# Halves of the 32 head weight tiles made ahead, kept in DRAM, and multiplied in three passes

## The chip, the cores and the metric

The kernel runs on one core of a Trainium2 chip. The metric is the time of one launch in device microseconds (us), the median of three runs. One further execution was recorded by the hardware profiler; all rows below are from it.

## The reference

The program is three transformer blocks on one sequence of 512 positions and 1024 channels, in float32. The change touches the projections of the end of the second block and of the third one's recurrent heads:

```
# second block, hybrid_layer: after the attention
term_i = sigmoid(h @ w_gate_i) * (ys[i] @ w_br[i])        # i = 0, 1, 2
ys[2]  = spatial(layernorm(gelu(h @ w_gv))) * gelu(h @ w_u) * silu(h @ w_gz)
x = x + gate * rmsnorm((term_0 + term_1 + term_2) @ w_out)
# third block, recurrent heads (8 heads of 128), hn = norm(x)*(1+scale)+shift
pq, pff, pfb, pi, pg, ... = split(hn @ w_in)
k, log_g = hgrn2_gates(f_logit, lb);  o = gla_chunked(q, k, i, log_g, s0)
```

Each of the eight heads needs four products of the 1024x128 slice of `w_in` with `hn` (1024x512): forward gate, backward gate, query and output gate. These are 32 weight tiles of 128x1024 numbers, 512 KB each.

## The kernel before, in words

**Weight stream.** All weights lie in one DRAM array `weights`, a row of 128x1024 tiles in the order of use. SyncE loads tile t into slot t % 8 of a ring in SBUF; the load of tile t waits until `w_used` says that tile t-8 is done (`load_tiles`, L211). TensorE adds 1 to `w_used` when it has finished a tile.

**Three passes.** A product is mostly made from two rounded parts: w = hi + lo, a = hi + lo, and the sum of hi*hi, hi*lo, lo*hi (`three`, L247 to L251, each pass in the type fp32r). GpSimd makes the two parts of a weight tile (`halve_tiles`, L226): L239 writes the rounded copy to one of three buffers, L241 subtracts it and leaves the rest in the ring slot. Because there are three buffers for the high part, GpSimd can be three tiles ahead of TensorE and no more. `tile_columns` (L253) then multiplies a tile with all 8 row blocks of the activations: 24 matmuls of 128x512.

**The stage behind the second attention.** `hybrid_jobs` lists 66 jobs, one weight tile each, in the order g1 (8), br0 (8), br1 (8), gv (8), u (8), gz (8), g2 (2), br2 (8), o (8). TensorE works through the list. Banks 0 to 3 of PSUM take turns for the single tiles, so that a job needs the bank that the job four places ahead of it used. ScalarE goes through the same list in order: for every job it waits until the tile is used and reads the bank with its activation function (L1703 for gv, L1718 for u, L1728 for gz); in the br2 jobs it rounds the merged terms (`high_m`, L1667), in the gz jobs the gated ones (`high_g`, L1671). VectorE follows: `branch` (L1810, L1813) multiplies a bank with its gate and adds it to the sum, `low_m` (L1862) makes the low part of a merged term. The first o job reads all eight merged terms, and waits for the low part of term k ahead of its products for k. In the gz jobs VectorE needs the silu of job g and frees the banks 4 and 5 in turn, into which TensorE's `spatial` products (L1571, L1575) go.

**The recurrent heads.** `recurrent_heads` walks 8 heads in 8 steps each. Per step TensorE makes `scores` (L2179, four 128x128 float32 matmuls) and one half of a projection of the next head (`project_half`, L2155): four plain float32 matmuls of 128x512 on the ring slot itself. In the last head the place of the projections is taken by halves of tiles of the next stage, in three passes (`tail_half`). VectorE makes `fill` (L2434 to L2436), `pick` (L2454) and `diff` (L2419 to L2422) in a step, and at some steps the sums of the next head (L2386), the decayed keys and the chunk states (L2471). Each step's scores wait for that step's `fill`; `pick` waits for the scores of the step before. ScalarE turns the gates of the next head at step 4 (`gates`, L2243, L2244), which frees the bank that TensorE's projection of step 4 needs.

## Time and profile before

| | us |
|---|---|
| median of three runs (3282.91 to 3283.69) | 3283.52 |
| the profiled execution | 3280.5 |
| its span, first to last instruction | 3278.8 |
| PE busy | 3161.3 (96%) |
| POOL busy | 1534.0 (47%) |
| DVE busy | 1630.6 (50%) |
| ACT busy | 1064.3 (32%) |
| mean granted TensorE clock | 0.989 of full |

PE is TensorE, DVE VectorE, ACT ScalarE, POOL GpSimd, SP SyncE. The matmuls are pipelined: a record lasts longer than the distance to the next one, so a pace is read from the starts. The weight loads `ring<-in_weights` are 535 of 512 KB, with a median of 3.3 us from issue to landing. The stage behind the second attention lies at about 1655 to 2035 us of the span, the heads at 2178 to 2556 us.

### The profile page before, as it was taken

Reading aid. Unit: us, or ns where it says so; the run is one execution under the profiler, and the core shown is the slowest. Engines: PE = TensorE matmul, PEld = TensorE weight load, DVE = VectorE, ACT = ScalarE, POOL = GpSimd, SP = SyncE. Lnnn points to the kernel's source line nnn. Section 1 sums busy time; section 2 is a strip of 40 time slices with the busy share of each in tenths; the row PEclk is TensorE's granted clock in tenths of the full one; section 3 lists DMA queues with packets and bytes.
Section 4 is the critical chain, followed back from the end, with each engine's and each line's share of the span. In section 5 each row is a group of like instructions: output and inputs, shape, how many; then the busy total and the mean of one; then the engine's idle time right before and its main releaser. Section 6 shows DMA issues by size and latency. Waiting matters only on the chain. (4 is left out here: it accounts for less than half of the span.)

```text
span 3278.8 us, 40501 instructions
## 1 busy us (share of the span) xinstructions
PE 3161.3 (96%) x14890; PEld 2434.6 (74%) x14890; DVE 1630.6 (50%) x2754; ACT 1064.3 (32%) x2039; POOL 1534.0 (47%) x875
## 2 busy tenths in 40 slices
PE   8999999999998999999999999899999999989998
PEld 7887897777765877777778777765556876868886
DVE  4761103433444054544531454427888897657731
ACT  2110202333334244444420123566666201331111
POOL 6665564343332534434456655710001554656664
PEclk9999999999999999999999999999999999999999
DMA  4233321322334322322234222311111221222221
GB/s 162 97 102 116 103 96 65 110 90 85 109 110 170 101 94 84 100 94 84 100 113 136 90 96 90 108 65 46 50 47 52 78 90 65 92 76 97 97 97 58
DMA packets 88471, 304.26 MB, mean 93 GB/s; under 512 B 9714, under 2 KB 11762, under 8 KB 88147
## 3 DMA queue, kind: packets, MB, share of 16 engines
q1 hardware_dynamic: 80352, 286.21, 25.8%
q10 hardware_dynamic: 7234, 12.98, 1.2%
q0 software_dynamic: 688, 2.49, 0.3%
q8 instruction: 119, 1.95, 0.2%
q14 instruction: 78, 0.63, 0.1%
HBM read 293.25 MB, written 5.77 MB: 91 GB/s over the span
## 5 line engine op out<-in xcount | busy, mean ns | idle before, releaser
L249 PE MATMUL psum<-arena_r,arena_r 128*128 128x512 f32 (+1 forms) x3096 | 1222.0, 395 | 40.4 <-DVEq L2848 13.2
L239 POOL TENSOR_SCALAR arena_r<-ring 128x1024 fp32r<-128x1024 f32 x431 | 460.5, 1068 | 1643.2 <-PE psum L251 1128.5
L250 PE MATMUL psum<-arena_r,arena_r 128*128 128x512 f32 (+1 forms) x3096 | 1197.1, 387 | 0.0
L251 PE MATMUL psum<-arena_r,ring_r 128*128 128x512 f32 (+1 forms) x3088 | 1194.3, 387 | 0.0
L241 POOL TENSOR_TENSOR ring_r<-ring,arena_r 128x1024 fp32r<-128x1024 f32 x431 | 1063.3, 2467 | 75.8 <-issue 39.3
L249 PEld LDWEIGHTS psum<-arena_r,arena_r 128*128 128x128 f32 x3096 | 584.7, 189 | 195.7 <-issue 65.2
L250 PEld LDWEIGHTS psum<-arena_r,arena_r 128*128 128x128 f32 x3096 | 585.1, 189 | 117.8 <-issue 4.6
L251 PEld LDWEIGHTS psum<-arena_r,ring_r 128*128 128x128 f32 x3088 | 583.5, 189 | 118.6
L876 DVE SCALAR_TENSOR_TENSOR arena<-arena,con,psum 128x512 f32<-128x512 f32 x64 | 47.8, 747 | 407.6 <-PE psum L801 407.6
L2155 PE MATMUL psum<-arena,ring 128*128 128x512 f32 x512 | 234.8, 603 | 14.4 <-ACT arena L2244 14.3
L2155 PEld LDWEIGHTS psum<-arena,ring 128*128 128x128 f32 x512 | 94.6, 194 | 114.2 <-issue 114.2
L2751 DVE SCALAR_TENSOR_TENSOR psum<-arena,par,psum 128x512 f32<-128x512 f32 x215 | 152.0, 752 | 8.9
L1425 DVE SCALAR_TENSOR_TENSOR arena<-arena,con,psum 128x128 f32<-128x128 f32 (+1 forms) x64 | 35.0, 547 | 223.1 <-PE psum L1275 223.1
L1338 ACT ACTIVATE arena<-arena,small 128x31 f32<-128x31 f32 (+2 forms) x192 | 90.5, 472 | 103.8 <-DVE small L1435 102.2
L931 ACT ACTIVATE arena<-arena,small 128x768 f32<-128x768 f32 x64 | 60.1, 940 | 166.5 <-DVE small L884 166.5
L2179 PEld LDWEIGHTS psum<-arena 128*128 128x128 f32 x512 | 67.9, 195 | 40.1 <-issue 23.0
L2948 DVE SCALAR_TENSOR_TENSOR psum<-arena,par,psum 128x512 f32<-128x512 f32 x132 | 93.3, 752 | 5.5 <-issue 0.4
L2265 ACT ACTIVATE arena<-arena 128x1024 f32<-128x1024 f32 x56 | 59.1, 1057 | 113.6 <-DVEq L2423 112.6
L571 DVE TENSOR_TENSOR arena<-arena 128x527 f32<-128x527 f32 (+3 forms) x40 | 58.0, 1450 | 52.4 <-ACTq L535 42.6
L677 PE MATMUL psum<-arena_r,arena_r 128*128 128x512 f32 x192 | 76.8, 400 | 4.8 <-POOLq L242 4.8
L2179 PE MATMUL psum<-arena 128*128 128x128 f32 x512 | 70.1, 281 | 9.6 <-DVEq L2437 7.3
L1446 DVE TENSOR_SCALAR arena<-arena,small 128x31 f32<-128x31 f32 (+2 forms) x192 | 76.0, 452 | 5.1
(415 smaller groups left out, 3895.1 us busy)
## 6 DMA issues: line engine op xcount, KB each, us to landing
ring<-in_weights SPq DMA_DIRECT2D x535, 512.0 KB, 3.3
gate_store<-arena ACTq DMA_DIRECT2D x14, 256.0 KB, 3.8
arena<-in_x_t SPq DMA_DIRECT2D x8, 256.0 KB, 5.7
arena<-arena ACTq DMA_DIRECT2D x16, 128.0 KB, 3.4
arena<-gate_store ACTq DMA_DIRECT2D x1, 2048.0 KB, 10.8
out_t<-arena SPq DMA_DIRECT2D x8, 256.0 KB, 2.2
arena<-gate_store ACTq DMA_DIRECT2D x1, 1536.0 KB, 7.4
arena<-in_w_ck POOLq DMA_DIRECT2D x1, 1024.0 KB, 10.8
```

Of the source, the lines that this page charges most:

```text
L239: nc.gpsimd.tensor_scalar(hi_part(t), src, 1.0, 1.0, ALU.mult, ALU.mult)
L241: nc.gpsimd.tensor_tensor(lo_part(t), src, hi_part(t).bitcast(F32), ALU.subtract)
L249: nc.tensor.matmul(out, w_hi, a_hi, start=start, stop=False)
L250: nc.tensor.matmul(out, w_hi, a_lo, start=False, stop=False)
L251: return nc.tensor.matmul(out, w_lo, a_hi, start=False, stop=stop)
L677: nc.tensor.matmul(psum[:, b], a_hi, w_hi[:, kk], start=(k == 0), stop=False)
L1338: nc.scalar.activation(score[b][:, lo:hi], score[b][:, lo:hi], ACT.Exp, bias=nmax[b][:, c:c + 1], accum_out=rsum[b][:, c:c + 1])
L1446: last = nc.vector.tensor_scalar(score[b][:, lo:hi], score[b][:, lo:hi], rinv[b][:, c:c + 1], gate, ALU.mult, ALU.mult)
L2155: last = nc.tensor.matmul(psum[:, b], slot(t % RING)[:, k], hn[:, k], start=(k == 0), stop=(k == KT - 1))
L2179: last = nc.tensor.matmul(psum[:, b, chunk(c)], lev[(s + 1) % 3][:, 0, chunk(c)], rhs, start=True, stop=True)
L2751: nc.vector.scalar_tensor_tensor(cv[:, m] if t == last_even else acc[t % 2], u[:, t:t + S], tap_w(t, m), acc[t % 2], ALU.mult, ALU.add)
L2948: nc.vector.scalar_tensor_tensor(out, src, w_t, a, ALU.mult, ALU.add)
```

## The change

1. The 32 head tiles leave their place in the weight stream and are spread over the list of jobs as `("park", j)`, from behind the fifth job to ahead of the third o job: 57 jobs lie between its ends, so that one or two jobs stand between two parks (in seven places only one).
2. A park tile is loaded like any other. ScalarE rounds it into one buffer `park_r` (tiles 60 and 61 of the arena), GpSimd subtracts it in the ring slot, SyncE writes both halves (512 KB each) to a DRAM array `half_store`. ScalarE does this behind its part of the job that stands five places ahead of the park, and waits first until the park before has been written (`parked`). TensorE, in the job behind the park, waits for the write ahead of its last products, and then adds 2 to `w_used`.
3. SyncE loads the tiles up to five places behind the park first, each with its wait on `w_used`, then waits for the subtraction and issues the two writes.
4. The head projections load 64 half tiles instead of 32 tiles, and are made with `three` on them.
5. The layer norm of the gv tiles on VectorE is made in two passes of four instructions instead of three passes, the first of them ahead of the root; ScalarE's root moves from job u 2 to u 1; `ones` and `stats` move to another buffer.

```
+HEAD_TILES = 32
+    for i, job in enumerate(work):
+        done = sum(c == "park" for c, _ in post)
+        if done < min(HEAD_TILES, max(0, i - 3) * HEAD_TILES // (len(work) - 9)):
+            post.append(("park", done))
+        post.append(job)
...
+                i = stored_half(t)
+                if 0 <= i < 2 * HEAD_TILES:
+                    sp.dma_start(lo_part(t).bitcast(F32), half_store[i // 2, i % 2]
+                                 ).then_inc(w_in[t % RING], 16)
...
         def tile_columns(...)
+                if kept is not None and k == KT - 1:
+                    pe.wait_ge(*kept)
-            last.then_inc(w_used, 1)
+            last.then_inc(w_used, 1 if kept is None else 2)
...
+            high_after, before = {}, []
+            for job in post:
+                if job[0] == "park":
+                    high_after.setdefault(before[-5 if len(before) >= 5 else 0], []).append(job[1])
+                else:
+                    before.append(job)
...
             def _(pool):
                 for job in post[NHI:]:
+                    if job[0] == "park":
+                        t = at[job]
+                        pool.wait_ge(park_hi_in, job[1] + 1)
+                        nc.gpsimd.tensor_tensor(lo_part(t), ring[...], park_r.bitcast(F32), ALU.subtract)
+                        pool.drain().then_inc(park_lo_in, 1)
+                        continue
...
             def _(sp):
-                load_tiles(sp, P0 + RING, END + 2 * KT - P0)
+                t = P0 + RING
+                for job in post:
+                    if job[0] == "park":
+                        p, j = at[job], job[1]
+                        load_tiles(sp, t, p + 6 - t)
+                        t = p + 6
+                        sp.wait_ge(park_lo_in, j + 1)
+                        sp.dma_start(half_store[j, 0], park_r.bitcast(F32)).then_inc(parked, 16)
+                        sp.dma_start(half_store[j, 1], lo_part(p).bitcast(F32)).then_inc(parked, 16)
+                load_tiles(sp, t, END + 2 * KT + RING - t)
...
+                def high_park(j):
+                    t = at["park", j]
+                    act.wait_ge(w_in[t % RING], 16 * (t // RING + 1))
+                    if j:
+                        act.wait_ge(parked, 32 * j)
+                    nc.scalar.activation(park_r, ring[...], ACT.Copy).then_inc(park_hi_in, 1)
...
+                for job in post:
+                    if job[0] != "park":
+                        take(job)
+                        for j in high_after.get(job, ()):
+                            high_park(j)
...
                 def project_half(hd, part, half):
-                    t = H0 + 4 * hd + PART[part]
+                    t = H0 + 8 * hd + 2 * PART[part]
...
-                        last = nc.tensor.matmul(psum[:, b], slot(t % RING)[:, k], hn[:, k], start=(k == 0),
-                                                stop=(k == KT - 1))
+                        last = three(psum[:, b], w_hi[:, k], w_lo[:, k], n_hi[k], n_lo[k], k == 0, k == KT - 1)
```

ScalarE at the end of the br2 jobs, before the change: L1667 is `high_m`, for the merged terms 5, 6 and 7, L1692 squares the context, and L1744 and L1745 belong to the o jobs.

```order
L1667 ACTIVATE arena_r_1_113<-arena 128x512
L1667 ACTIVATE arena_r_1_114<-arena 128x512
L1667 ACTIVATE arena_r_1_115<-arena 128x512
L1692 ACTIVATE arena<-arena 128x256 x8
L1744 ACTIVATE arena<-psum 128x512
```

The same place with the change: L1721 is `high_m`, for the terms 2 to 7, and L1731 is `high_park`, here for the parks 30 and 31, of which park 30 stands behind the first o job and park 31 behind the second.

```order
L1721 ACTIVATE arena_r_1_110<-arena 128x512
L1721 ACTIVATE arena_r_1_111<-arena 128x512
L1731 ACTIVATE arena_r_2_14815<-ring 128x1024
L1721 ACTIVATE arena_r_1_112<-arena 128x512
L1731 ACTIVATE arena_r_2_14815<-ring 128x1024
L1721 ACTIVATE arena_r_1_113<-arena 128x512
L1721 ACTIVATE arena_r_1_114<-arena 128x512
L1721 ACTIVATE arena_r_1_115<-arena 128x512
```

The rounding of park 31 has moved in between the terms 4 and 5; it waits for the write of park 30.

GpSimd at the parks 3 to 5 with the change (jobs br0 3 to br0 5): L257 and L259 make the halves of a job's tile, L1685 subtracts a park tile.

```order
L1685 TENSOR_TENSOR ring_r_50<-ring,arena_r_2_14815 128x1024
L257 TENSOR_SCALAR arena_r_2_221<-ring 128x1024
L259 TENSOR_TENSOR ring_r_51<-ring,arena_r_2_221 128x1024
L1685 TENSOR_TENSOR ring_r_52<-ring,arena_r_2_14815 128x1024
L257 TENSOR_SCALAR arena_r_2_209<-ring 128x1024
L259 TENSOR_TENSOR ring_r_53<-ring,arena_r_2_209 128x1024
L257 TENSOR_SCALAR arena_r_2_215<-ring 128x1024
L259 TENSOR_TENSOR ring_r_54<-ring,arena_r_2_215 128x1024
L1685 TENSOR_TENSOR ring_r_55<-ring,arena_r_2_14815 128x1024
```

Before, the pairs of L239 and L241 stood there without anything between them; now the halves of the job behind a park stand behind the park's subtraction.

## Rows read from the trace of the kernel before

**Rows 1.** Busy time by stretch: length, PE, PEld, DVE, ACT, POOL, granted clock, DMA share, GB/s.
```profile
1780.00:1823.00 43.00, 43.00 (x192) 35.61 (x191) 1.62 (x2) 3.35 (x5) 28.44 (x17) 1.00 0.40 135
...
2300.00:2385.00 85.00, 81.25 (x345) 48.60 (x344) 68.38 (x157) 57.55 (x88) 0.00 (x0) 1.00 0.15 50
```
**Rows 2.** Timeline, heads, TensorE: start, duration, engine, line, count [idle before <- releaser].
```profile
2303.66 3.60 PE L2155 MATMUL psum<-arena,ring 128*128 128x512 f32 x8
2307.10 1.05 PE L2179 MATMUL psum<-arena 128*128 128x128 f32 x8
2307.99 3.60 PE L2155 MATMUL psum<-arena,ring 128*128 128x512 f32 x8
...
2323.86 3.67 PE L2155 MATMUL psum<-arena,ring 128*128 128x512 f32 x8 [1.55 <-ACT arena L2244]
...
2332.52 1.16 PE L2179 MATMUL psum<-arena 128*128 128x128 f32 x8 [0.33 <-DVEq L2437]
```
**Rows 3.** Timeline, last head, TensorE with a half tile in three passes.
```profile
2520.05 0.48 PE L249 MATMUL psum<-arena_r,arena_r 128*128 128x512 f32 x1
...
2520.37 0.39 PE L250 MATMUL psum<-arena_r,arena_r 128*128 128x512 f32 x1
...
2522.89 1.05 PE L2179 MATMUL psum<-arena 128*128 128x128 f32 x8
```
**Rows 4.** Timeline, last head, VectorE: the picks of two steps.
```profile
2520.24 0.74 DVE L2454 COPY_PREDICATED arena<-arena,psum 128x512 f32<-128x512 int32 x1 [0.19 <-issue]
...
2524.22 0.74 DVE L2454 COPY_PREDICATED arena<-arena,psum 128x512 f32<-128x512 int32 x1 [0.19 <-issue]
```
**Rows 5.** Timeline, one head, VectorE: picks and the second chunk state.
```profile
2299.80 0.74 DVE L2454 COPY_PREDICATED arena<-arena,psum 128x512 f32<-128x512 int32 x1 [0.18 <-issue]
...
2304.13 0.73 DVE L2454 COPY_PREDICATED arena<-arena,psum 128x512 f32<-128x512 int32 x1 [0.54 <-PE psum L2111]
...
2317.91 0.73 DVE L2454 COPY_PREDICATED arena<-arena,psum 128x512 f32<-128x512 int32 x1 [0.19 <-PE psum L2179]
...
2339.38 1.19 DVE L2471 SCALAR_TENSOR_TENSOR arena<-arena,small,psum 128x128 f32<-128x128 f32 x3 [1.83 <-PE psum L2195]
...
2342.32 0.73 DVE L2454 COPY_PREDICATED arena<-arena,psum 128x512 f32<-128x512 int32 x1 [0.19 <-issue]
```
**Rows 6.** Timeline, stage behind the attention, GpSimd: the halves of one tile.
```profile
1704.32 1.05 POOL L239 TENSOR_SCALAR arena_r<-ring 128x1024 fp32r<-128x1024 f32 x1 [1.85 <-PE psum L251]
1705.53 2.39 POOL L241 TENSOR_TENSOR ring_r<-ring,arena_r 128x1024 fp32r<-128x1024 f32 x1
```
**Rows 7.** DMA issues by kind: count, KB each, median us to landing.
```profile
ring<-in_weights SPq DMA_DIRECT2D x535, 512.0 KB, 3.3
gate_store<-arena ACTq DMA_DIRECT2D x14, 256.0 KB, 3.8
...
out_t<-arena SPq DMA_DIRECT2D x8, 256.0 KB, 2.2
```
**Rows 8.** The stretch with the fastest transfers (columns as in rows 1).
```profile
10.00:20.00 10.00, 10.00 (x38) 8.02 (x37) 2.46 (x5) 3.28 (x5) 7.10 (x5) 1.00 1.03 411
```
**Rows 9.** Timeline, ScalarE: a rounding of 128x512 and an activation of 128x1024.
```profile
1885.63 0.63 ACT L1671 ACTIVATE arena_r<-arena 128x512 fp32r<-128x512 f32 x1
...
2344.68 1.06 ACT L2265 ACTIVATE arena<-arena 128x1024 f32<-128x1024 f32 x1 [5.38 <-DVEq L2423]
```
**Rows 10.** Timeline, br2 jobs, VectorE: `branch` and `low_m`.
```profile
1952.36 0.69 DVE L1810 TENSOR_TENSOR arena<-arena,psum 128x512 f32<-128x512 f32 x1 [3.73 <-PE psum L251]
...
1954.29 2.60 DVE L1862 TENSOR_TENSOR arena_r<-arena,arena_r 128x512 fp32r<-128x512 f32 x1 [0.21 <-issue]
```
**Rows 11.** Timeline, gz jobs, VectorE: the product with the silu.
```profile
1893.20 1.04 DVE L1854 TENSOR_TENSOR arena<-arena 128x512 f32<-128x512 f32 x1 [3.17 <-ACTq L1729]
```
**Rows 12.** TensorE's waits between 1640 and 2107 us: line <- releaser, total, times, longest.
```profile
PE psum L249 <- ACT arena L1703: 1.3, 1, 1.3
PE psum L1571 <- issue: 0.7, 1, 0.7
```

More of the change, by code:

```diff
@@ L88, in hybrid_jobs @@
     early = early_gates()
-    post = [(n, m) for n in ("g1", "br0", "br1", "gv", "u", "gz", "g2", "br2", "o")
+    work = [(n, m) for n in ("g1", "br0", "br1", "gv", "u", "gz", "g2", "br2", "o")
             for m in range(KT) if (n, m) not in early]
+    post = []
+    for i, job in enumerate(work):
[3 more added lines that the diff above has]
+        post.append(job)
     return pre, slots, post
@@ L251, in three, with tile_columns @@
             return nc.tensor.matmul(out, w_lo, a_hi, start=False, stop=stop)
[L253 removed]
+        def tile_columns(pe, t, bank, hi, lo, k0=0, n_k=KT, lo_sem=None, kept=None):
             pe.wait_ge(w_split, split_no[t] + 1)
@@ L995, in hybrid_block @@
                 at[job] = t
-                if job[0] != "mod":
+                if job[0] not in ("mod", "park"):
                     to_split(t, 1)
@@ L1552, in hybrid_block @@
             to_split(CT0, 2 * KT)
-            singles_post = [job for job in post if job[0] != "gv"]
+            singles_post = [job for job in post if job[0] not in ("gv", "park")]
             pbank = {job: (i + 1) % 4 for i, job in enumerate(singles_post)}
@@ L1557, in _, with kept @@
             def _(pe):
+                def kept(job):
+                    before = post[post.index(job) - 1]
+                    return (parked, 32 * (before[1] + 1)) if before[0] == "park" else None
                 def one(job, hi, lo, lo_sem=None):
-                    tile_columns(pe, at[job], pbank[job], hi, lo, lo_sem=lo_sem)
+                    tile_columns(pe, at[job], pbank[job], hi, lo, lo_sem=lo_sem, kept=kept(job))
                 def sum_z(m):
@@ L1579, in _ @@
                     kind, m = job
+                    if kind == "park":
+                        continue
                     if kind in ("g1", "u", "g2"):
@@ L1600, in _ @@
                                                         stop=(k == KT - 1))
-                        last.then_inc(w_used, 1)
+                            if kk == 0 and kept(job) is not None:
+                                pe.wait_ge(*kept(job))
+                        last.then_inc(w_used, 1 if kept(job) is None else 2)
                     elif kind == "gz":
@@ L1671, in high_g, with take @@
                     nc.scalar.activation(yg_hi[m], yg[:, m], ACT.Copy).then_inc(yg_hi_in, 1)
-                for job in post:
+                def high_park(j):
[3 more added lines that the diff above has]
+                        act.wait_ge(parked, 32 * j)
+                    nc.scalar.activation(park_r, ring[:, t % RING * 1024:(t % RING + 1) * 1024],
+                                         ACT.Copy).then_inc(park_hi_in, 1)
+                def take(job):
                     kind, m = job
@@ L1826, in _ @@
                 dve.drain().then_inc(var_in, 1)
+                dve.wait_ge(tab_got, 48)
+                for j in range(4):
+                    nc.vector.scalar_tensor_tensor(vt[:, j], vt[:, j], stats[:, 48 + 2 * j:49 + 2 * j],
+                                                   ln_bc[:, 0:D], ALU.subtract, ALU.mult)
                 dve.wait_ge(root_in, 1)
@@ L1829, in _ @@
                 dve.drain()
-                dve.wait_ge(tab_got, 48)
                 for j in range(4):
-                    nc.vector.tensor_scalar(vt[:, j], vt[:, j], stats[:, 48 + 2 * j:49 + 2 * j],
-                                            stats[:, 60 + j:61 + j], ALU.subtract, ALU.mult)
-                dve.drain()
-                for j in range(4):
-                    nc.vector.tensor_tensor(vt[:, j], vt[:, j], ln_bc[:, 0:D], ALU.mult)
-                dve.drain()
-                for j in range(4):
-                    nc.vector.tensor_tensor(vt[:, j], vt[:, j], ln_bc[:, D:2 * D], ALU.add)
+                    nc.vector.scalar_tensor_tensor(vt[:, j], vt[:, j], stats[:, 60 + j:61 + j],
+                                                   ln_bc[:, D:2 * D], ALU.mult, ALU.add)
                 nc.vector.memset(ones, 1.0)
@@ L3128, in host @@
     kv = b0 + D
+    heads = np.concatenate([a["w_in_3"][0][:, i * D + m * P:i * D + (m + 1) * P] for m in range(KT)
+                            for i in (1, 2, 0, 4)], axis=1)
     heads2 = [4 * (2 * (p // 4) + half) + p % 4 for p in range(KT) for half in range(2)]
@@ L3139, in host @@
             "br1": blocks(a["w_br_2"][0, 1][perm]), "br2": blocks(a["w_br_2"][0, 2]),
-            "gv": wide_blocks(w[:, c0 + D:c0 + 2 * D]), "u": blocks(w[:, c0:c0 + D]),
+            "gv": wide_blocks(w[:, c0 + D:c0 + 2 * D]), "u": blocks(w[:, c0:c0 + D]), "park": blocks(heads),
             "gz": blocks(w[:, c0 + 2 * D:c0 + 3 * D]), "o": blocks(a["w_out_2"][0])}
@@ L3164, in host @@
     part = [w[:, i * D:(i + 1) * D] for i in range(9)]
-    heads = np.concatenate([part[i][:, m * P:(m + 1) * P] for m in range(KT) for i in (1, 2, 0, 4)],
-                           axis=1)
     gates = np.concatenate([part[i][:, m * P:(m + 1) * P] for m in range(KT) for i in (1, 2)], axis=1)
@@ L3172, in host @@
     mixed = np.concatenate([kind[c][m:m + 1] for c, m in tail_order()])
-    third = [blocks(gates), wide_blocks(part[3]), blocks(heads),
+    third = [blocks(gates), wide_blocks(part[3]),
              mixed, blocks(a["w_cv_out_3"][0]), blocks(a["w_out_3"][0]),
```

58 lines of the change are left out of this document (36 added, 22 removed).

## The prediction

> **What bounds the kernel now.** I read the busy time by stretch first, then the timelines of the two stages that the change touches, then the DMA table. In the stage behind the attention TensorE is never idle while GpSimd works two thirds of the time [rows 1]: 192 matmuls in 43.0 us, 0.224 us each, so that a job of 24 takes 5.44 us, with its first one. The reader is to see that every wait put on TensorE there is paid in full. In the heads both TensorE (81 of 85 us) and VectorE (68 of 85) are nearly full [rows 1]; busy time does not tell which one sets the pace, the timelines do.
>
> **Heads, the gain.** Four plain products take 3.44 us, from one start to the next [rows 2]. Four in three passes take 2.84 us, from 2520.05 to 2522.89 [rows 3]. (By durations, three passes of 0.39 would look as dear as the plain form; starts decide.) A half of a tile saves 0.60 us, and there are 64: 38 us if TensorE alone set the pace.
>
> It doesn't. In the last head TensorE already works in three passes, and there VectorE's picks are 3.98 us apart with only the 0.19 us of issue ahead of them [rows 4]: a plain step costs VectorE 3.98 us, against the 4.33 that TensorE's step takes now (3.44 and 0.89 for the scores [rows 2]). So per head:
> - from the pick of step 0 to that of step 3's end VectorE takes 18.11 us now, with waits on TensorE such as the 0.54 of its second pick [rows 5]. Freed, it needs 4.0 (the wait for the head's outputs stays), twice 3.98, and 5.39 for the step with the decayed keys, whose pick waits 0.19 and no more: 17.35. Gain 0.75.
> - from there to the next head it takes 24.41 us, with one wait on TensorE, 1.83 ahead of the second state [rows 5]. Behind the scores of step 6, which wait for VectorE [rows 2], there is one projection half on that path: gain 0.60.
> - the projection of step 4 waits for ScalarE's gates, which hang on VectorE. TensorE's idle 1.55 us there [rows 2] becomes about 4, and costs nothing but perhaps clock.
>
> 1.35 us by 7 heads is 9.5. The eight halves of the first head's projections, ahead of the loop, are bound by TensorE: 8 by 0.60 is 4.8. Together **-14.3 us**. Bounds: 38 if VectorE's order yields to it, 8 if the first head hides half of its own. I take the value that the picks show.
>
> **Parks, the ring of waits.** A park costs ScalarE 1.06 us [rows 9], GpSimd one more subtraction of 2.39, with drain 2.5 [rows 6], and SyncE two writes. There is one buffer: write of park j, rounding of j+1, subtraction, write. With S for the time from the issue to the landing of both writes a round is about 4.0 + S. TensorE's work between two parks is 57 / 32 jobs of 5.44, 9.7 us.
>
> S is not in the trace. A 256 KB write landed in 2.2 us from SyncE's queue and 3.8 from ScalarE's, a 512 KB load in 3.3 [rows 7]; at 411 GB/s [rows 8] another 256 KB adds 0.6. From below: 2.2 and three times 0.6 is 4.1. From above: 3.8 and 1.9, with the load of 512 KB that goes out just ahead of it (1.3) and two issues, is 7.5; with two more loads beside it 8. I take 5.5, nearer to the SyncE row since the writes are on that queue. A round is then 9.5, just under TensorE's 9.7: no flood, but every dependence on the ring shows.
>
> The Trainium skill (DMA: Bandwidth & Descriptors, Anatomy of one DMA) says that the semaphore of a DMA fires only when the last byte is confirmed in its target, and that DRAM is the slowest to confirm. The 3.8 against the 2.2 of rows 7 agree with it for one queue and not for the other; by its fit (2.0 us and bytes at 436 GB/s) S would be 4.4 and the time 3285, as an estimate by that page.
>
> The price of the ring, with S = 5.5:
> 1. **Single-job gaps.** Where only one job lies between two parks, GpSimd cannot start the halves of the next job until the second park is subtracted. The write of the first park is issued when the job two places before is used, and lands S - 5.4 into the lone job. Then 1.2 for ScalarE, 2.6 for the subtraction, 3.65 for the halves [rows 6, 9]: TensorE wants them at 5.44, so it waits S - 3.4 = 2.1. Of seven such gaps, one lies in the longer gz jobs and one (behind o 0) is covered below: 5 by 2.1 is **10.5**. With two jobs in the gap the same chain has 3.4 us to spare.
> 2. **The first o job.** ScalarE's rounding of park 31 stands ahead of its rounding of the merged terms 5, 6, 7, and waits for the write of park 30. SyncE issues that only when the last br2 job is used, at the very start of o 0. From there: 5.5 write, 1.2 rounding of the park, 0.6 term 5 [rows 9], then on VectorE low 5 (2.6), branch 7 (1.9), low 6 (2.6), low 7 (2.6) [rows 10], 0.7 for the last products: 17.8 us against 5.4. Where GpSimd is idle beside them the lows are faster, by 2 or 3. I take **11.5** (9 to 14).
> 3. **gz.** ScalarE's silu of gz 0 stands behind its rounding of park 22, so behind the write of park 21, issued at the end of gz 1: 5.5 + 1.2 + 0.6, then 1.04 [rows 11] and 0.69 on VectorE free the bank: 1.7 late, and 1.3 more if a table has to be loaded. I take **2**.
> 4. **u 0.** The same with the banks of gv: 2.3 instead of 1.3 [rows 12]: **1**.
> 5. The layer norm in two passes ends about 5 us sooner; it was late by at most the 0.7 of rows 12: **-0.7**.
>
> Sum +24.3. The 64 loads in the heads (1 MB per 10 us, a quarter of the 411 GB/s of rows 8) have a head's time each and cost nothing; if that cover failed, TensorE would wait at the ring.
>
> GpSimd's 32 added subtractions also meet VectorE's work. The 2.60 of `low_m` against 0.69 for `branch` on the same size [rows 10] is what that meeting looks like. The Trainium skill (SBUF — State Buffer, SBUF: two separate sides) gives it as a lock of the port pair that VectorE and GpSimd share, so that one waits out the other; that speaks against adding GpSimd work here, and only the lows above are late enough for it to count.
>
> **Sum.** 24.3 - 14.3 = +10.0. The profiled execution of before took 3280.5 (span 3278.8 and 1.7 around it), so 3290.5; the median of the runs stands 3.0 above that execution: **3293.5**.
>
> **Rivals.**
> - *Slack absorbs the ring.* S at its lower bound 4.1: gaps 5 by 0.7, o 0 10, gz 0.6, u 0 nothing, sum 13.4 after the norm: 3283.5 + 13.4 - 14.3 = 3282.6. For it: the 2.2 of rows 7; against: the load just ahead in the queue, and the 3.8.
> - *TensorE sets the heads' pace after all.* The whole 38 come back: 3283.5 + 24.3 - 38 = 3269.8. For it: PE's 81 of 85 [rows 1]; against: rows 4.
> - *The ring sets the stage's pace.* From S above 5.7 a round is longer than 9.7, and above about 7 the slack of one round is gone. At S = 8 the 25 double gaps cost 1.1 each, the seven single ones 6.6 less gz's relief: about 60, with o 0 and gz 18: 3283.5 + 70 - 14 = about 3340; at S = 7, with single gaps 18, o 0 13, gz and u 0 6 and 10 for the rounds over 9.7, about 3315. For it: writes and 2.8 loads per round share the queue; against: the DMA share of 0.40 [rows 1].
> - *It doesn't do what it says*: plain and split products cost the same behind each other, no gain, 3308. Rows 2 and 3 speak against it.
>
> **Chances.** What a measurement can tell here from no change is 0.2%, 6.6 us: 3276.9 to 3290.1. Forecast 0.45 (own range 3287 to 3301, of which 0.10 is within 0.2%); slack 0.25 (0.18 within, 0.07 faster); TensorE's pace 0.13, faster; ring's pace 0.12 and no gain 0.05, slower. Faster 0.20, same 0.28, slower 0.52. The range leaves out the far ends of the second and third rival: 3270 to 3318.
>
> **What would show it.** Picks 3.98 us apart in all heads and a head 1.35 us shorter (42.5 now); TensorE idle about 4 us at step 4. In the stage behind the attention: a wait of about 2 us behind each lone job, released by GpSimd; one of some 11 us in o 0, released by `low_m`; writes of 5 to 6 us for the pair. I am wrong if heads lose 5 us each, if o 0 shows no wait, or if the pair lands in over 7 us.

## The result: slower by 1.3%

The changed kernel takes 3323.24 us (median of 4, 3321.03 to 3325.03), the kernel before 3283.22 in the same rounds (3281.99 to 3283.69): a ratio of 1.0126, 95% interval 1.0114 to 1.0138. Forecast were 3293.5 us and 3270 to 3318. The sign was right, the size was not: +40.0 us where my sum said +10.0, and outside the range. Several terms of the sum have to be looked for.

| | before | after |
|---|---|---|
| span of the profiled execution, us | 3278.8 | 3323.3 |
| first matmul of the stage behind the attention | 1654.95 | 1658.95 |
| first scores of the heads (end of the prologue) | 2215.11 | 2264.90 |
| scores that open the last head | 2516.56 | 2560.49 |
| HBM written, MB | 5.77 | 39.32 |

By differences of these marks: 4.0 us ahead of the change (in the traces of the runs below, which have nothing new there, this matmul starts between 1655.5 and 1660.6; in the two that are the kernel before with waits added behind this place, e5 and e6, at 1658.6 and 1657.7, so that is scatter), +45.8 from there to the first scores (the stage, the context's projections and the heads' prologue), and -5.9 in the loop of the heads. The prologue itself, from the first head's first projection to the first scores, went from 37.1 to 31.5 us. So the stage costs **+51.4**, the heads give **-11.4**, and behind them 0.6 is added. My terms were +24.3 and -14.3.

### The profile page after: what moved, and what is told of

It reads as the page before. It is cut to its first block, busy times and chain, and to the rows that moved or that the text cites. A ratio compares the mean times of both kernels' runs of the same rounds, so it can differ in the third digit from the quotient of the medians.

```text
span 3323.3 us, 41266 instructions
## 1 busy us (share of the span) xinstructions
PE 3149.7 (95%) x15146; PEld 2502.0 (75%) x15146; DVE 1628.9 (49%) x2750; ACT 1095.9 (33%) x2071; POOL 1609.7 (48%) x907
## 3 DMA queue, kind: packets, MB, share of 16 engines
HBM read 326.81 MB, written 39.32 MB: 110 GB/s over the span
## 4 chain that ended last, share of the span: by engine, by line
PE 27%; DVE 9%; POOLq 5%; DVEq 5%; issue 3%; ACT 1%; DMA 0%; ACTq 0%; SPq 0%; POOL 0%
PE psum L267 7%; PE psum L268 7%; PE psum L269 7%; POOLq L260 3%; DVE psum L2819 2%; DVEq L2818 2%; POOLq L258 1%; POOLq L1688 1%; DVE arena L2522 1%; DVE arena L2504 1%; DVEq L2505 1%; DVE arena L2502 1%; PE psum L2046 1%; PE psum L2048 1%; PE psum L2047 1%
## 5 line engine op out<-in xcount | busy, mean ns | idle before, releaser
L269 PE MATMUL psum<-arena_r,ring_r 128*128 128x512 f32 (+1 forms) x3344 | 1303.8, 390 | 0.0
L267 PE MATMUL psum<-arena_r,arena_r 128*128 128x512 f32 (+1 forms) x3096 | 1228.7, 397 | 68.6 <-POOLq L260 22.6
L257 POOL TENSOR_SCALAR arena_r<-ring 128x1024 fp32r<-128x1024 f32 x431 | 462.1, 1072 | 1548.0 <-PE psum L269 1021.7
L259 POOL TENSOR_TENSOR ring_r<-ring,arena_r 128x1024 fp32r<-128x1024 f32 x431 | 1060.2, 2460 | 76.1 <-issue 43.7
L267 PEld LDWEIGHTS psum<-arena_r,arena_r 128*128 128x128 f32 x3096 | 587.6, 190 | 227.0 <-issue 68.2
L269 PEld LDWEIGHTS psum<-arena_r,ring_r 128*128 128x128 f32 x3344 | 637.6, 191 | 132.0
L267 PE MATMUL psum<-arena_r,ring_r 128*128 128x512 f32 x256 | 112.4, 439 | 28.7 <-ACT arena L2312 28.7
L1731 ACT ACTIVATE arena_r<-ring 128x1024 fp32r<-128x1024 f32 x32 | 33.9, 1060 | 281.4 <-DMA half_store<-ring_r 281.3
L1685 POOL TENSOR_TENSOR ring_r<-ring,arena_r 128x1024 fp32r<-128x1024 f32 x32 | 77.2, 2412 | 63.8 <-ACT arena_r L1731 62.0
L268 PE MATMUL psum<-arena_r,ring_r 128*128 128x512 f32 x256 | 104.7, 409 | 0.0
L2247 PEld LDWEIGHTS psum<-arena 128*128 128x128 f32 x512 | 66.5, 195 | 28.2 <-DVEq L2505 21.4
L2247 PE MATMUL psum<-arena 128*128 128x128 f32 x512 | 70.9, 282 | 16.5 <-DVEq L2505 13.3
## 6 DMA issues: line engine op xcount, KB each, us to landing
arena<-gate_store ACTq DMA_DIRECT2D x1, 2048.0 KB, 11.5
```

Of the source, the lines that this page charges most:

```text
L257: nc.gpsimd.tensor_scalar(hi_part(t), src, 1.0, 1.0, ALU.mult, ALU.mult)
L259: nc.gpsimd.tensor_tensor(lo_part(t), src, hi_part(t).bitcast(F32), ALU.subtract)
L267: nc.tensor.matmul(out, w_hi, a_hi, start=start, stop=False)
L268: nc.tensor.matmul(out, w_hi, a_lo, start=False, stop=False)
L269: return nc.tensor.matmul(out, w_lo, a_hi, start=False, stop=stop)
L1685: nc.gpsimd.tensor_tensor(lo_part(t), ring[:, t % RING * 1024:(t % RING + 1) * 1024], park_r.bitcast(F32), ALU.subtract)
```

## The profile after: the stage

Busy time by stretch (columns as in rows 1). First the kernel before, from 1650 us, where the stage begins, to 2180, where its heads begin; then the same stretch and two shorter ones of the changed kernel:

```profile
1650.00:2180.00 530.00, 515.16 (x2412) 418.35 (x2411) 206.48 (x202) 169.05 (x254) 315.98 (x175) 1.00 0.30 102
```
```profile
1650.00:2180.00 530.00, 481.52 (x2193) 387.59 (x2190) 185.57 (x175) 152.20 (x220) 378.99 (x200) 0.96 0.54 190
...
1777.00:1783.00 6.00, 6.00 (x16) 4.70 (x17) 0.00 (x0) 1.06 (x1) 5.67 (x3) 0.55 0.40 157
1790.00:1830.00 40.00, 36.76 (x151) 29.80 (x150) 4.98 (x4) 7.59 (x9) 30.06 (x17) 0.91 0.71 259
```

TensorE is no longer full where [rows 1] had 43.00 of 43.00; the DMA share rose from 0.40 there to 0.71 in 1790 to 1830. And the granted clock, 1.00 in the long stretch before, is 0.96. The timeline of TensorE in the changed kernel names the waits:

```profile
1722.25 0.50 PE L267 MATMUL psum<-arena_r,arena_r 128*128 128x512 f32 x1 [3.20 <-POOLq L260]
1776.79 0.80 PE L267 MATMUL psum<-arena_r,arena_r 128*128 128x512 f32 x1 [5.27 <-POOLq L260]
1777.38 0.63 PE L268 MATMUL psum<-arena_r,arena_r 128*128 128x512 f32 x1
1777.81 0.63 PE L269 MATMUL psum<-arena_r,ring_r 128*128 128x512 f32 x1
...
1782.46 0.40 PE L268 MATMUL psum<-arena_r,arena_r 128*128 128x512 f32 x1
1782.69 0.40 PE L269 MATMUL psum<-arena_r,ring_r 128*128 128x512 f32 x1
...
1821.03 0.79 PE L1632 MATMUL psum<-arena_r,arena_r 128*128 128x512 f32 x1 [3.24 <-POOLq L260]
1849.22 0.47 PE L267 MATMUL psum<-arena_r,arena_r 128*128 128x512 f32 x1 [3.43 <-ACT arena L1765]
1883.22 0.80 PE L267 MATMUL psum<-arena_r,arena_r 128*128 128x512 f32 x1 [4.92 <-POOLq L260]
1929.14 2.07 PE L1604 MATMUL psum<-arena,vecs 1*128 1x512 f32 x2 [4.12 <-DVE arena L1914]
2000.93 0.79 PE L267 MATMUL psum<-arena_r,arena_r 128*128 128x512 f32 x1 [3.24 <-POOLq L260]
2040.77 0.79 PE L267 MATMUL psum<-arena_r,arena_r 128*128 128x512 f32 x1 [7.41 <-DVE arena_r L1926]
2044.97 0.79 PE L267 MATMUL psum<-arena_r,arena_r 128*128 128x512 f32 x1 [2.56 <-DVE arena_r L1926]
```

Two things are to be seen. First, the places are those of the prediction, one by one: five waits for GpSimd, at the five lone jobs (19.9 us; forecast 10.5), o 0 (10.0 in two pieces; 11.5), gz (4.1; 2), the bank of gv (3.43, where [rows 12] had 1.3; forecast 1 more). All gaps from the first matmul of the stage to the first projection of the heads grew from 13.1 to 47.9 us. Second, behind all of these waits but the first (3.20 us), 6 to 12 matmuls start 0.43 us apart and not 0.23 (1777.38, 1777.81, ... and then 1782.46, 1782.69), in o 0 one behind the first piece and 7 behind the second. That is the lower of the two levels, 1.2 GHz for 2.4: the granted clock of 1777 to 1783 is 0.55. 61 more matmuls of 512 columns have that pace than before (75 against 14), 0.20 us dearer each: that is 12.2 us, which **no term of my sum held**. 35 and 12 make 47 of the 51. About 4 more lie at the edges of the waits: from start to start each is 0.16 us longer than the gap shown, the matmul behind it is followed by the next only after 0.31 to 0.59 us, and the two of L1604 take 1.0 us each there and not 0.5.

One lone gap, link by link (SyncE's issues, ScalarE's rounding, GpSimd's subtractions, TensorE):

```profile
1761.04 0.43 SPq L1707 DMA_DIRECT2D half_store<-arena_r  x1
1761.52 0.47 SPq L1708 DMA_DIRECT2D half_store<-ring_r  x1
...
1769.24 1.06 ACT L1731 ACTIVATE arena_r<-ring 128x1024 fp32r<-128x1024 f32 x1 [11.64 <-DMA half_store<-ring_r]
1770.38 2.37 POOL L1685 TENSOR_TENSOR ring_r<-ring,arena_r 128x1024 fp32r<-128x1024 f32 x1 [5.96 <-ACT arena_r L1731]
...
1773.00 1.20 POOL L257 TENSOR_SCALAR arena_r<-ring 128x1024 fp32r<-128x1024 f32 x1 [0.25 <-issue]
...
1774.35 2.34 POOL L259 TENSOR_TENSOR ring_r<-ring,arena_r 128x1024 fp32r<-128x1024 f32 x1 [0.15 <-issue]
```

From the first write's issue to the rounding that waits for both, S is 8.2 us here. My chain said a lone gap costs S - 3.4 = 4.8; TensorE waits 5.27. At 1722.25 the pair took 6.2 (1708.58 to 1714.82): 2.8 by the chain, 3.20 in the trace. S, taken as 5.5, was too small: over the 31 pairs that a rounding waited for it is 4.4 to 8.2, 6.3 in the median, and 6.2 to 8.2 at the five lone jobs. The chain held there to within 0.5 us in four of five. At 1883.22 it gives 2.9 and TensorE waits 4.92: GpSimd's halves of that job take 1.95 and 3.12 us and not 1.05 and 2.40, beside VectorE's layer norm of gv (1877.65 to 1884.20). That is 1.6 us which don't come from S. The DMA table shows the landings (columns as in rows 7):

```profile
ring_r<-half_store SPq DMA_DIRECT2D x64, 512.0 KB, 4.0
half_store<-arena_r SPq DMA_DIRECT2D x32, 512.0 KB, 5.0
half_store<-ring_r SPq DMA_DIRECT2D x32, 512.0 KB, 5.7
```

The Trainium skill (DMA: Bandwidth & Descriptors, Anatomy of one DMA) would give an estimate of 3.2 us for one such write by its fit, and 4.4 for the pair; it states the fit for transfers that GpSimd issues, one at a time, and these go out from SyncE among loads. The trace does not agree; its 5.0 and 5.7 decide.

## The profile after: the heads

TensorE in one head of the changed kernel (L2247 are the scores, L267 with `ring_r` a projection from stored halves):

```profile
2352.35 1.05 PE L2247 MATMUL psum<-arena 128*128 128x128 f32 x8
2355.98 1.05 PE L2247 MATMUL psum<-arena 128*128 128x128 f32 x8
...
2369.30 0.61 PE L267 MATMUL psum<-arena_r,ring_r 128*128 128x512 f32 x1 [3.80 <-ACT arena L2312]
```

A step of four projections and scores is 3.63 us (2352.35 to 2355.98), where [rows 2] had 4.33. The head before it opens at 2304.69 and the next at 2387.03: 41.17 us a head, where before it was 42.52. That is 1.35 less than the 42.52, the forecast to the digit (others 41.15 to 41.50, before 42.36 to 42.53). The idle time at step 4 is 3.80 to 4.5 us, forecast "about 4", and it costs clock there: 0.96 for 2350 to 2435. VectorE's picks show who sets the pace:

```profile
2349.95 0.75 DVE L2522 COPY_PREDICATED arena<-arena,psum 128x512 f32<-128x512 int32 x1 [0.19 <-PE psum L2178]
2353.93 0.75 DVE L2522 COPY_PREDICATED arena<-arena,psum 128x512 f32<-128x512 int32 x1 [0.19 <-issue]
2357.92 0.75 DVE L2522 COPY_PREDICATED arena<-arena,psum 128x512 f32<-128x512 int32 x1 [0.19 <-issue]
```

3.98 and 3.99 apart, as in [rows 4]. But the last head but one, between the scores at 2511.83 and 2560.49, took 48.66 us, where before it took 42.51; there the head ahead of it had been the long one, 46.39. In either kernel GpSimd halves three of the next stage's four first tiles in the long head. GpSimd in it before:

```profile
2442.56 1.54 POOL L239 TENSOR_SCALAR arena_r<-ring 128x1024 fp32r<-128x1024 f32 x1 [288.29 <-DMA ring<-in_weights]
...
2451.86 1.05 POOL L239 TENSOR_SCALAR arena_r<-ring 128x1024 fp32r<-128x1024 f32 x1 [5.02 <-DMA ring<-in_weights]
...
2468.08 1.05 POOL L239 TENSOR_SCALAR arena_r<-ring 128x1024 fp32r<-128x1024 f32 x1 [12.17 <-DMA ring<-in_weights]
```

VectorE and GpSimd in the 48.66:

```profile
2525.12 0.42 DVE L2488 TENSOR_TENSOR arena<-arena 128x256 f32<-128x256 f32 x1
...
2525.52 1.27 POOL L257 TENSOR_SCALAR arena_r<-ring 128x1024 fp32r<-128x1024 f32 x1 [315.84 <-DMA ring<-in_weights]
2525.79 1.27 DVE L2490 TENSOR_TENSOR arena<-arena 128x256 f32<-128x256 f32 x1
2526.94 2.40 POOL L259 TENSOR_TENSOR ring_r<-ring,arena_r 128x1024 fp32r<-128x1024 f32 x1 [0.15 <-issue]
2527.17 4.15 DVE L2465 TENSOR_TENSOR arena<-arena 128x512 f32<-128x512 f32 x2
```

An operation of 0.42 us takes 1.27, and two of 0.69 take 4.15 (2.71 and 1.52): one that meets GpSimd's ends 0.3 us behind it, or 0.5 where it is 512 wide. The three halvings start 9.3 and 16.2 us apart before, and 4.1 and 4.4 in the changed kernel (2525.52, 2529.59, 2534.02), one behind the other. With half tiles in the ring, the eight places reach half as far ahead, and the tiles of the next stage come closer together: their loads go out at 2522.1, 2522.5 and 2530.3, where before it was 2439.2, 2448.7 and 2464.3. Against the durations of the same operations in undisturbed heads, VectorE loses 3.43 us in three operations of the long head before, and 7.51 in six in the changed kernel; the heads are 3.9 and 7.5 us longer than undisturbed ones. The head ahead of the long one is 1.0 us longer (42.15) with no work of GpSimd in it; that stays open.

## The experiments

All times are medians; ratios go against the kernel before in the same rounds (3281.7 to 3283.1 us).

| run | us | ratio, 95% interval |
|---|---|---|
| e1_round_late | 3304.21 | 1.0068 (1.0053 to 1.0083) |
| e2_halves_first | 3306.88 | 1.0073 (1.0058 to 1.0088) |
| e3_heads_only | 3272.94 | 0.9970 (0.9958 to 0.9981) |
| e4_both | 3285.48 | 1.0010 (1.0001 to 1.0020) |
| e5_idle_short | 3296.22 | 1.0040 (1.0027 to 1.0054) |
| e6_idle_long | 3330.42 | 1.0149 (1.0132 to 1.0166) |
| e7_two_buffers | 3292.28 | 1.0032 (1.0020 to 1.0044) |
| e8_two_late | 3278.48 | 0.9987 (0.9977 to 0.9996) |
| e9_small_writes | 3293.15 | 1.0037 (1.0023 to 1.0050) |
| e10_sync_holds | 3277.03 | 0.9983 (0.9975 to 0.9992) |
| e11_tail_one_input | 3272.19 | 0.9968 (0.9956 to 0.9980) |
| e12_park_first | 3290.15 | 1.0025 (1.0015 to 1.0034) |

**Heads alone.** One park in place of 32, whose halves all 64 loads of the heads read (so the heads use wrong weights):

```
-        if done < min(HEAD_TILES, max(0, i - 3) * HEAD_TILES // (len(work) - 9)):
+        if done < min(1, max(0, i - 3) * HEAD_TILES // (len(work) - 9)):
-                    sp.dma_start(lo_part(t).bitcast(F32), half_store[i // 2, i % 2]
+                    sp.dma_start(lo_part(t).bitcast(F32), half_store[0, i % 2]
```

> Only the heads' side: one park instead of 32, and all 64 half tiles of the heads are read from that one pair (so the heads' projections use the wrong weights). The stage behind the attention is almost that of before, the heads are those of the changed kernel. Theory VECTOR (VectorE paces the heads): 5.6 less ahead of the loop and 6 to 9.5 in it: 3268 to 3272. Rival TENSOR (the loop follows TensorE): 38 less, 3245. Rival NOTHING (the gain is eaten by the slower clock behind TensorE's 4 us waits): 3280 or more.

Measured 3272.94. So the heads give about 10 us and the parks cost 50. TensorE does not set the heads' pace, and "no gain" is out as well.

**Orders.** First only ScalarE's list (a park's rounding stands two jobs later), then only GpSimd's (its subtraction behind the halves of the next job), then both:

```
-                    high_after.setdefault(before[-5 if len(before) >= 5 else 0], []).append(job[1])
+                    high_after.setdefault(before[-3], []).append(job[1])
```
```
+                seq, done = [], None
                 for job in post[NHI:]:
                     if job[0] == "park":
+                        done = job
+                        continue
+                    seq.append(job)
+                    if done:
+                        seq.append(done)
+                        done = None
+                for job in seq:
```

> The changed kernel (3323.2), with ScalarE's rounding of a park tile moved from behind its part of the job five places ahead of the park to that of the job three places ahead. Theory ORDER: the 40 us come from what stands behind what on ScalarE and GpSimd. Then the waits of o 0 (7.4 + 2.6 us), gz 3 (4.1) and u 0 (3.4, now 1.3) go, about 15 us, and with them the slow clock behind o 0 and gz 3, about 5: 3303. The five GpSimd waits of 3.2 to 5.3 us behind lone jobs stay. Rival TRAFFIC: the writes and loads in the queue set the pace, the order doesn't matter: 3320 to 3326.

> The changed kernel, with GpSimd making the halves of the job behind a park ahead of the park's subtraction. ORDER: the five waits behind lone jobs (3.2, 5.3, 3.2, 4.9, 3.2 = 19.9 us) shrink to under 1 each, and the four stretches of slow clock behind them (2.4 each) go: 27 less, 3296; o 0, gz and u 0 keep theirs. TRAFFIC: the write of a park now goes out later and lands later, so TensorE waits on it instead: 3323 or more.

> Both moves together (rounding three places ahead; halves ahead of the subtraction). ORDER: 20 + 27 less than 3323: 3276, under the kernel before by 7; no wait in the stage over 2 us and a granted clock of 1.00 in it. TRAFFIC: 3320 or more.

The late rounding gave 19.0 us: the waits of o 0 and gz are gone, those for GpSimd are not (30.1 us in 16, of which 6.0 in 7 stand behind the stage in the kernel before too). The other order gave 16.4, ten short of its forecast: GpSimd's waits are gone, but o 0 (8.0), gz (4.5) and new ones for the writes stay. Together they gave 37.8, the sum of the two (35.4) within the noise, and less than I had expected of them (47). What is left in e4 against the heads alone, 12.5 us, is seen in part in the table of waits:

```profile
PE psum L1632 <- DMA half_store<-ring_r: 6.4, 2, 5.0
...
PE psum L267 <- DMA half_store<-ring_r: 3.4, 4, 2.3
```

TensorE itself waits here for a write to land before it frees the park's tile.

**The size of S.** The changed kernel with writes of 64 columns out of 1024 (all but the first park's; the heads read the first one's halves, so they use wrong weights):

```
+                        n = 64 if j else 1024
-                        sp.dma_start(half_store[j, 0], park_r.bitcast(F32)).then_inc(parked, 16)
+                        sp.dma_start(half_store[j, 0][:, 0:n], park_r.bitcast(F32)[:, 0:n]).then_inc(parked, 16)
```

> The changed kernel, with the writes of the halves cut from 512 KB each to 32 KB (64 of 1024 columns; only the first park is written in full, and the heads load that one's halves 32 times, so the heads use wrong weights; loads in the heads have their size). Orders, waits and buffers stay. The term S of my sum falls to about 2.5 us. By the formula of my sum (lone gaps S - 3.4, o 0 S + 6, gz S - 3.8, with S = 2.5) lone gaps cost nothing, o 0 8.5, gz nothing: 3283 + 8.5 + 4 (what the scatter ahead of the change took) - 11.5 (what the heads gave) = 3280 to 3286 us. If instead the added work of ScalarE and GpSimd makes TensorE wait, not the landing of the writes: 3305 us or more.

3293.15: 30 us of the 50 go, with order, waits and buffers as they were. It still missed my 3280 to 3286. The pair does not land in 2.5 us: the rounding waits 2.0 to 5.5 us for it, 3.4 in the median. One of the slower ones:

```profile
1757.86 0.43 SPq L1708 DMA_DIRECT2D half_store<-arena_r  x1
...
1758.34 0.43 SPq L1709 DMA_DIRECT2D half_store<-ring_r  x1
...
1762.37 1.06 ACT L1732 ACTIVATE arena_r<-ring 128x1024 fp32r<-128x1024 f32 x1 [10.90 <-DMA half_store<-ring_r]
```

That is 4.5 us, and TensorE waits 1.65 behind it; the chain says 1.1. GpSimd's waits were 0.49 to 2.10, 6.2 in six; the longest, 2.10, came with an S of 3.1, by which the chain gives nothing: there GpSimd's halves took 1.74 and 3.12 us beside the layer norm again. And o 0 waits 8.9, gz 1.5, and 27 more matmuls than before start at the slower pace (5.4 us). So S is the larger part of what the parks cost, and not all of it.

**One buffer or two.** The second high buffer lies in tiles 58 and 59 until gz ends, with a semaphore of its own:

```
-                    if j:
-                        act.wait_ge(parked, 32 * j)
+                    same = [i for i in range(j) if park_buf[i] == park_buf[j]]
+                    if same:
+                        act.wait_ge(*written(same[-1]))
```

> The changed kernel, with two buffers for the high halves in turn (the second one free until gz ends), so that ScalarE's rounding of a park waits for the write of the park before the last one and not of the last; orders on the engines as they are. ONE BUFFER (the round write, rounding, subtraction, write is what makes TensorE wait at the lone jobs): the five waits behind lone jobs (19.9 us) shrink to under 1 each, and with them their slow stretches; o 0 keeps its wait (10 us, only one buffer is left there): about 3290 us. ORDER (GpSimd's subtraction ahead of the halves of the next job, whatever the buffers): at least half of the waits stay, 3305 us or more. TRAFFIC (two 512 KB writes a round delay the loads themselves): 3315 or more.

> The kernel of the run that had both orders changed (roundings of the parks one to two jobs later on ScalarE, GpSimd's subtraction behind the halves of the next job; 3285.5 us), and now the two buffers too. What it still lost against the heads alone (3272.9) were 12.5 us, with three TensorE waits of 5.05, 2.28 and 1.34 us, put down to the landing of the low half's write. ONE BUFFER: a late write delays the next rounding, so the waits build up over rounds; with two they go, 3275 to 3278 us. TRAFFIC: the write of each park lands too late by itself (TensorE holds the ring's tile until then), 3284 to 3290 us.

3292.28 and 3278.48: the first as the one-buffer theory has it, the second 0.5 above its range, with 3.7 us of TensorE's waits for the writes still there, which is the other theory's mechanism in small. In e7 GpSimd's waits shrank at three of the lone jobs and stayed at two (2.71 and 3.39, the second in br2, where there is one buffer again), and o 0 kept 9.9. It moved 31 us, as the small writes moved 30: shorten S, or take away what waits for it.

**Who holds the tile.** TensorE's wait ahead of the release becomes SyncE's, ahead of the load that goes there:

```
-                if kept is not None and k == KT - 1:
-                    pe.wait_ge(*kept)
+                if t in held_back:
+                    sp.wait_ge(*held_back[t])
```

> The kernel with both orders changed and two buffers (3278.5 us), with the hold of the ring's tile moved: TensorE no longer waits for the writes of a park to land before it frees the tile; SyncE waits for them ahead of the load that goes into that tile, two to three jobs later. There TensorE had three waits for half_store<-ring_r (3.0 us), one of 0.7 in the gv jobs, and 1.4 us of slow matmuls. LANDING (the write of the low half reaches TensorE only through this wait): all of these go, 3273 to 3276 us, under the kernel before by 0.2 to 0.3%. TRAFFIC (then SyncE waits in TensorE's place, loads go out later and TensorE waits for GpSimd's halves): 3278 us or more.

> The kernel of the other run of this pair without its change on GpSimd's list: there each park's subtraction stands again ahead of the halves of the next job, as in the changed kernel; roundings later, two buffers and SyncE's hold stay. With one buffer this order cost 19 us more than the other (3304.2 against 3285.5). ORDER (the place on GpSimd costs by itself): TensorE waits for GpSimd's halves behind parks as it did, 3285 us or more. ONE BUFFER (it costs only where the rounding came late, since that waited for the last park's writes): under 3281 us, no wait for GpSimd over 2 us.

3277.03, a little above my 3273 to 3276. It is 1.5 us under e8, which is inside the scatter of both. TensorE has no wait for a write left; SyncE has them (31.2 us in 22), and TensorE waits for GpSimd 2.2 us more than the 6.0 in 7 of the kernel before:

```profile
PE psum L269 <- POOLq L262: 8.2, 9, 1.6
...
PE psum L269 <- DVE arena_r L1948: 2.0, 2, 1.8
```
```profile
1650.00:2180.00 530.00, 512.92 (x2409) 415.98 (x2406) 202.62 (x198) 197.40 (x277) 397.78 (x207) 1.00 0.55 196
```

The DMA share is 0.55, as in the changed kernel (0.54), and the granted clock is back at 1.00: the traffic alone costs little. With GpSimd's list as it was (e12) it is 3290.15, 13 us more, and waits up to 4.43 for GpSimd are back:

```profile
PE psum L269 <- POOLq L262: 19.5, 12, 4.4
```

So this order costs by itself, and not only where the rounding is late because of the buffer. A subtraction that stands ahead of the next halves carries any lateness of the rounding over to TensorE.

**The price of the clock.** In the kernel before, 8 jobs are held by two or by six copies of ScalarE:

```
+                    if job in held:
+                        pe.wait_ge(hold, held.index(job) + 1)
```

> The kernel before, with one addition: ahead of 8 jobs of the stage behind the attention (br0 2, 4, 6, br1 0, 2, 4, 6, gv 0) TensorE waits for six copies of 128x512 by ScalarE that start when the job before is used. Six copies with their drains are about 4.3 us (0.63 each and the drain), so 8 waits of about 4.3 us. It has no halves and no writes. IDLE ALONE: what stood idle is all that is lost, 8 x 4.3 = 34 us, 3317 us. CLOCK: behind each wait some 12 matmuls start 0.427 apart instead of 0.227, as behind the waits of the changed kernel; 2.4 us more each, 8 x 6.7 = 54 us, 3337 us.

> As the run of the kernel before with 8 added waits (six copies: 8 x 4.39 us of idle, 12.7 us of slow matmuls, +47.3 us), with two copies in place of six: 8 waits of about 1.4 us. CLOCK PER IDLE TIME (slow matmuls in proportion to what stood idle): 8 x 1.4 x 1.38 = +15.5 us, 3298.5. CLOCK ONLY BEHIND LONG WAITS (a wait under 2 us leaves the matmuls behind it at 0.227): 8 x 1.4 = +11 us, 3294.3, and no slow stretch behind these waits in the trace.

TensorE of the one with six, then of the one with two:

```profile
1711.13 0.79 PE L249 MATMUL psum<-arena_r,arena_r 128*128 128x512 f32 x1 [4.24 <-ACTq L1681]
1711.72 0.63 PE L250 MATMUL psum<-arena_r,arena_r 128*128 128x512 f32 x1
1712.14 0.63 PE L251 MATMUL psum<-arena_r,ring_r 128*128 128x512 f32 x1
```
```profile
1709.22 0.50 PE L249 MATMUL psum<-arena_r,arena_r 128*128 128x512 f32 x1 [1.44 <-ACTq L1681]
1709.57 0.40 PE L250 MATMUL psum<-arena_r,arena_r 128*128 128x512 f32 x1
1709.81 0.40 PE L251 MATMUL psum<-arena_r,ring_r 128*128 128x512 f32 x1
```

Six: +47.3 us, of which 8 x 4.39 = 35.1 is idle and 12.7 slow matmuls, 1.6 behind each wait (I had 2.4). Two: +13.7 against 8 x 1.60 = 12.8 idle, and no slow matmul. (Idle is counted here from start to start less a matmul's 0.227, which is 0.16 more than the gap of the row.) (In e5's expectation the numbers of e6 are those of its trace, which I had read by then.) So the waits of over 4 us cost a third more than their length in this stage, those of 1.4 us nothing more. In between the other traces go both ways: 7 slow matmuls stand behind waits of 1.50 us (e9) and 1.84 (e11), none behind 2.44 and 2.94 (e1) and the 3.20 of the changed kernel. The length of a wait alone does not tell.

**The last head but one** (the expectation calls it the last). GpSimd makes the low halves of the next stage's first four tiles by an operation of one input, times zero; they are zero, which the output lacks:

```
+                if one_input:
+                    nc.gpsimd.tensor_scalar(lo_part(t), src, 0.0, 1.0, ALU.mult, ALU.mult)
```

> The kernel with both orders changed, two buffers and the hold on SyncE (3277.0 us), with another operation of GpSimd in the last head: the low halves of the four tiles behind the heads come from one input (tile by zero, a TENSOR_SCALAR of 1.05 us) in place of the subtraction of two inputs (2.4 us), so these four low halves are zero and the output lacks their part. In the trace each of these subtractions stretches two products of VectorE from 0.42 to 1.2 and 2.6 us, some 3 us, and the last head took 48.7 us where its own steps say 45.1. MEETING (GpSimd's two-input operation holds VectorE up, and that is what the heads did not gain): the last head shortens by 3 to 3.6 us, 3273.5 us, and products of 0.42 us everywhere in it. OWN STEPS (the last head is longer for another reason, such as the loads of the tail): 3276 to 3278 us.

3272.19, 4.8 less than e10. From the first scores to those that open the last head it is 293.0 us (2216.68 to 2509.65), in e10 297.2 (2215.22 to 2512.41), and the head in question takes 46.35 for 50.06. In it VectorE's operations that stand beside GpSimd's lose 4.96 us for 8.89, nearly the 5.2 and 8.9 by which these heads are longer than undisturbed ones. So the meeting of the two engines is what this head lacked. The one-input operation is no cure, only shorter; VectorE, whose products here have two inputs in SBUF, and GpSimd in it:

```profile
2476.58 0.42 DVE L2515 TENSOR_TENSOR arena<-arena 128x256 f32<-128x256 f32 x1
2476.78 1.12 POOL L259 TENSOR_SCALAR arena_r<-ring 128x1024 fp32r<-128x1024 f32 x1 [315.37 <-DMA ring<-in_weights]
2476.91 1.27 DVE L2516 TENSOR_TENSOR arena<-arena 128x256 f32<-128x256 f32 x1
2478.07 1.04 POOL L262 TENSOR_SCALAR ring_r<-ring 128x1024 fp32r<-128x1024 f32 x1 [0.16 <-issue]
2478.10 1.28 DVE L2517 TENSOR_TENSOR arena<-arena 128x256 f32<-128x256 f32 x1
```

The Trainium skill (SBUF — State Buffer, Who interferes with whom) says that a VectorE operation with two inputs in SBUF contends with GpSimd's reads, and that the second to issue is fully blocked until the first ends. These rows agree: 0.42 becomes 1.27 and 1.28, each ending 0.3 us behind GpSimd's.

## Why the prediction was wrong

Two steps failed: the clock behind the waits, which the sum put at nothing for the stage, and S, which it took too small. By the prediction's own steps:

- *The gain in the heads.* Right in kind: VectorE sets the pace, 1.0 to 1.4 us a head in the undisturbed ones behind the first, 3.98 between picks, step 4's wait. The prologue gave 5.6 for 4.8. The loop gave 5.9 for 9.5: the first head gained 2.8 and not 1.35, and the last two stretches lost 8.5 us against undisturbed heads, 4.6 more than before (e11: 4.8 us back for lighter halvings). I had cited this meeting for the parks and did not ask where the four tiles behind the heads would now be halved. 2.9 us of the miss.
- *The parks' chain of waits.* Right: five lone jobs, o 0, gz and the bank of gv, each where it was forecast. That it is this chain is shown by removing links one at a time (e1, e2, e7), all at once (e10 gives back 46 of 50 us with every write still made) and by shrinking S (e9 gives 30).
- *The clock.* **The term that was missing, and the largest.** For the heads I wrote "perhaps clock", for the stage nothing, though every wait there is followed by matmuls that TensorE is bound by. It is 12.2 us in the changed kernel, and about 4 more lie at the edges of the waits; in e6, where nothing but waits was added, it is 1.6 behind each of 4.2 us.
- *S.* **This term was mis-sized.** I took 5.5, "nearer to the SyncE row", and it was 6.3 in the median, 6.2 to 8.2 at the lone jobs. The row that I leaned on, `out_t` of 2.2 us in [rows 7], is for writes of 256 KB at the end of the program, with no load among them. Here two loads of 512 KB stand beside each pair, and even 32 KB pairs took 3.4 in the median. Put into my own formulas, the measured S makes the five lone gaps 5.9 us dearer, gz 0.5, the bank of gv 0.8 and o 0 0.8: 8.0 together.
- *The other sizes of the chain.* The waits were 11.2 us longer than forecast in all, 3.2 more than S explains. The lone gap beside the layer norm gave 1.6, the table load (1.28 at 1924.89), which I had named and priced at 1.3 and left out of the 2, gave gz its 1.3, and each chain ran 0.3 to 0.6 us longer than its parts. Against that o 0 came out 2.4 us under its chain. That GpSimd's work meets VectorE's I had allowed only for the lows.
- *The ring's pace* as a rival: its outcome (3315 to 3340) came true at a median S of 6.3, its mechanism only in part. The double gaps cost nothing visible in the trace; the lone ones and the clock made up the sum. I gave it 0.12. Its sum for S = 8 doesn't add up as written either: 60 and 18 are 78, and not the 70 that goes into the 3340.

In the profiled executions the change is +44.5 and my sum +10.0, so 34.5 are missing: 4.0 of scatter ahead of the change, 2.9 in the heads, 0.6 behind them and 27.1 in the stage. Of these the longer waits are 11.2 (S 8.0 of them) and the clock 12.2; the edges of the waits, about 4 by the rows, are the rest.

A version that is a little faster than the kernel before came out of it: e10, 0.9983 (0.9975 to 0.9992), with both orders changed, two buffers and the hold on SyncE. Against the heads alone (3272.9) it still pays 4 us for its parks.

## What to carry to other kernels

Where work is slipped in between jobs of an engine that is never idle, write down the round of waits that it forms, and ask of each link who is queued behind it: here the same operations and the same 34 MB of writes cost 50 us or 4, by the order on two engines, one more buffer and which engine waits for the landing. Take the landing time of a transfer from a row with the same queue and the same company, not from the quietest one, and carry its upper end in the range. To a wait on TensorE of several microseconds add what the matmuls behind it can lose to the clock. Where GpSimd's work moves in time, look for the two-input operations of VectorE that it will now stand beside.

## What the runs showed of the hardware that I had not expected

- A pair of 32 KB writes among the loads of one queue took 2.0 to 5.5 us (median 3.4) to be seen by the waiting engine; a pair of 512 KB in the same places 4.4 to 8.2 (median 6.3). So half of S stays with a sixteenth of the bytes. With the loads and writes of e10 the medians of the two writes fell from 5.0 and 5.7 us to 2.9 and 4.2 at the same DMA share: the share alone does not set them. Which transfer held which was not tried.
- Eight idles of 4.2 us lost 1.6 us each in slow matmuls behind them, eight of 1.4 us none; single ones of 1.5 to 3.2 us went either way.
- GpSimd's operation of one input holds up VectorE's products of two SBUF inputs as its subtraction does, for as long as it lasts (0.42 us became 1.27 beside one of 1.12). VectorE's picks, with an input from PSUM, kept their 0.73 to 0.75 us beside it.
